# An up projection by Strassen's seven block products, summed on in PSUM, in a hybrid retention and convolution layer

**Profile.** One profiled execution on the slowest core, in us unless ns is written; L12 is line 12 of the kernel. 1 busy time (PEld: TensorE's weight loads), 2 busy tenths in 40 slices (PEclk: granted clock), 3 DMA queues, 4 the chain that ended last, 5 costly groups with the idle time before them and its releaser, 6 DMA issues.

```text
span 1595.1 us, 27092 instructions; the slowest of 8 cores (1587.9 to 1595.1 us)
## 1 busy us (share of the span) xinstructions
PE 1560.0 (98%) x9033; PEld 865.0 (54%) x9118; DVE 825.8 (52%) x1528; ACT 426.0 (27%) x857; POOL 257.2 (16%) x468
## 2 busy tenths in 40 slices
PE   4999999999999999999999999999999999999997
PEld 2555556655664455555665566444555566556653
DVE  2566673257322766677424732276666852473226
ACT  1455521112110055552211211005555211121100
POOL 1122211012110222221101210022222110121101
PEclk9999999999999999999999999999999999999999
DMA  9966696569962699669665996369999987578622
GB/s 190 146 94 98 99 202 103 92 111 165 174 100 52 132 183 209 123 119 200 106 102 106 152 179 107 53 132 172 205 125 146 143 173 111 86 126 159 103 44 79
DMA packets 87782, 207.45 MB, mean 130 GB/s; under 512 B 32992, under 2 KB 34656, under 8 KB 87648
## 3 DMA queue, kind: packets, MB, share of 16 engines
q0 software_dynamic: 40752, 149.70, 59.2%
q1 hardware_dynamic: 46320, 54.96, 15.1%
q10 hardware_dynamic: 576, 1.05, 0.2%
HBM read 329.11 MB, written 19.96 MB: 219 GB/s over the span
## 4 chain that ended last, share of the span: by engine, by line
PE 92%; DVE 3%; DMA 2%; issue 2%; POOL 1%; DVEq 0%; ACTq 0%; POOLq 0%; SPq 0%
PE P L954 22%; PE P L554 14%; PE P L834 12%; PE P L755 11%; PE P L1013 8%; PE P L856 8%; PE P L519 7%; PE P L920 4%; PE P L708 2%; PE P L642 2%; DMA sb_cst<-cs 1%; PE P L638 1%; POOL sb_stat L892 1%; DMA sb_W<-wb 1%; PE P L602 1%
## 5 line engine op out<-in xcount | busy, mean ns | idle before, releaser
L954 PE MATMUL P<-sb_R,sb_W 128*128 128x384 bf16 x2112 | 345.7, 326 | 0.0
L954 PEld LDWEIGHTS P<-sb_R,sb_W 128*128 128x128 bf16 x2112 | 206.1, 98 | 136.2
L188 POOL DMA_DIRECT2D sb_W<-wb x278 | 152.7, 554 | 760.8 <-PE P L954 283.0
L554 PE MATMUL P<-sb_W,sb_xT 128*128 128x512 bf16 x1076 | 251.7, 379 | 1.5 <-issue 0.4
L755 PE MATMUL P<-sb_xT,sb_W 128*128 128x384 bf16 x1152 | 196.1, 326 | 0.0
L554 PEld LDWEIGHTS P<-sb_W,sb_xT 128*128 128x128 bf16 x1104 | 106.6, 98 | 125.3 <-issue 2.8
L519 PE MATMUL P<-sb_xT,sb_W 128*128 128x384 bf16 x768 | 142.9, 332 | 17.7 <-ACT sb_xT L1054 13.8
L755 PEld LDWEIGHTS P<-sb_xT,sb_W 128*128 128x128 bf16 x1152 | 111.4, 98 | 74.9 <-issue 0.8
L849 DVE TENSOR_TENSOR sb_scr<-P,sb_scr 128x384 f32<-128x384 f32 x96 | 53.4, 557 | 189.5 <-PE P L856 159.7
L959 ACT ACTIVATE sb_scr<-P 128x384 f32<-128x384 f32 x132 | 64.7, 490 | 265.4 <-PE P L954 255.7
L834 PE MATMUL P<-sb_xT,sb_W 128*128 128x384 bf16 x768 | 133.2, 326 | 0.0
(11 more groups left out here) (97 smaller groups left out, 1641.8 us busy)
## 6 DMA issues: line engine op xcount, KB each, us to landing
sb_W<-wb POOLq DMA_DIRECT2D x278, 512.0 KB, 10.9
sb_xres<-xp SPq DMA_DIRECT2D x16, 512.0 KB, 14.3
sb_xres<-sret SPq DMA_DIRECT2D x16, 512.0 KB, 12.7
ss_o<-sb_xres SPq DMA_DIRECT2D x16, 512.0 KB, 13.5
yp<-sb_RA SPq DMA_DIRECT2D x15, 512.0 KB, 4.7
sb_lnp<-lnp SPq DMA_DIRECT2D x12, 512.0 KB, 11.4
sb_xT<-xT POOLq DMA_DIRECT2D x5, 768.0 KB, 13.9
sb_cst<-cs SPq DMA_DIRECT2D x6, 384.0 KB, 10.2
```

The source lines that it names most:

```text
L188: (self.E[q].dma_start_transpose if turn else self.E[q].dma_start)(out=o, in_=i).then_inc(self.dsem[key], 16)
L554: S.pe([(lambda kc=kc: nc.tensor.matmul(P[b][:, :], xtile(s, kc, t), ws[kc // 4][:, kc % 4, :], start=(kc == 0), stop=(kc == 7)), [wc_(s, ...
L954: S.pe([(lambda kc=kc: nc.tensor.matmul(P[b][:, 0:n], w[:, kc, ji * 128:ji * 128 + 128], hT(kc, c0, c0 + n), start=(kc == 0), stop=(kc == 7)),
```

**Old kernel.**

| what | value |
|---|---|
| device time, median of 3 runs | 1596.88 us (1592.21 to 1795.8) |
| time of the profiled execution | 1596.18 us |
| its span on the slowest core | 1595.1 us |
| spans of the 8 cores | 1587.9 to 1595.1 us |
| granted TensorE clock of the cores | 0.996 to 0.999 |
| PE busy | 1560.0 us (98%), 9033 matmuls |
| DVE busy | 825.8 us (52%) |
| ACT busy | 426.0 us (27%) |
| POOL busy | 257.2 us (16%) |
| share of the chain that ended last | PE 92%, DVE 3%, DMA 2%, issue 2%, POOL 1% |
| of it the up projection (L954) | 22% |

**Task.**

```python
# proj = x @ w_in, split into q k v g (retention), cb cc cx (short conv), gr gc (gates)
m = jax.nn.sigmoid(gr) * r + jax.nn.sigmoid(gc) * c
h = layer_norm(DEEPNORM_ALPHA * x + m @ w_o, ln1_g, ln1_b)
a, b = jnp.split(h @ w_up, 2, axis=-1)          # h: (tokens, 1024), w_up: (1024, 2 * 2816)
y = layer_norm(DEEPNORM_ALPHA * h + (jax.nn.silu(a) * b) @ w_down, ln2_g, ln2_b)
```

**Patch.** Groups 6 to 21 are formed as a 2x2 block product. The blocks of h are the two halves of the tokens (384 each) by the two halves of the contraction (4 blocks of 128 each); the blocks of the weights are the a and the b part by the same two halves. `x_sums` forms four sums of blocks of `hT` once a stage (128x1536 elements of bf16 each), `w_sums` four sums of weight blocks for each pair of groups (128x1024 each), all on VectorE, all bf16 in SBUF. `seven` then runs seven products of 4 matmuls of 384 columns for each group, in place of eight. The shared sums are carried on in PSUM: ScalarE copies the bank of the first product into a second bank, and later products accumulate onto it there (two such banks, used in turn, each written once by one matmul at the start of a stage). Five ScalarE operations and four VectorE operations of 128x384 make the two halves of `zT` of a group. The products of neighbouring groups are interleaved by slots, seven a group. The second step of LayerNorm 1 moves from the first six groups into these slots, one tile a pair of groups. The sums use the space of `xT`, so the loads of the next stage's `xT` and states move from before the up projection to after the first unit of the down projection, which is split in two parts. Groups 0 to 5 are as before.

```diff
--- before.py
+++ after.py
@@ -375,6 +375,10 @@
         zloc = [(SET[1], 1536 * i) for i in range(8)] + [(UB, 1536 * i) for i in range(4)] \
             + [(MT, 1536 * i) for i in range(8)] + [(XR, 1536 * i) for i in range(2)]
         zT = [V3(r, o, 1, TS, BF16) for (r, o) in zloc]
+        HALF = TS // 2
+        xsum = [V3(SET[0], 4 * TS * i, 4, HALF, BF16) for i in range(4)]
+        wsum = [[V3(XR, 3072 + 6144 * p + 2048 * i, 4, 256, BF16) for i in range(3)] for p in range(2)]
+        tmp = [V3(XT, 4 * HALF * i, 1, HALF, F32) for i in range(8)]
 
         held = []
         holding = [False]
@@ -966,6 +970,148 @@
                 units.append(u)
             return units
 
+        def tt_op(eng, o, a, b, op, rd, wr):
+            S.op(eng, lambda: (nc.vector if eng == "dve" else nc.gpsimd).tensor_tensor(out=o, in0=a, in1=b, op=op), reads=rd, writes=wr)
+
+        def x_sums():
+            b11, b12, b21, b22 = [(hT((k, k + 4), c, c + HALF), hT.c((k, k + 4), c, c + HALF)) for k in (0, 4) for c in (0, HALF)]
+            t1, t2, t3, t4 = [(v((0, 4)), v.c()) for v in xsum]
+            return [lambda o=o, a=a, b=b: tt_op("dve", o[0], a[0], b[0], ALU.subtract, [a[1], b[1]], [o[1]])
+                    for o, a, b in ((t1, b12, b11), (t3, b22, b12), (t2, b22, t1), (t4, b21, t2))]
+
+        def w_half(s, key, i):
+            o = wslot[s, key] * 4096 + 2048 * i
+            return WR.ap(o, 1024, BF16).rearrange("p (k n) -> p k n", k=4), WR.cells(o, 2048)
+
+        def w_sums(s, jp):
+            def at():
+                a = [w_half(s, ("UA", jp), i) for i in range(2)]
+                b = [w_half(s, ("UB", jp), i) for i in range(2)]
+                return a, b, [(v((0, 4)), v.c()) for v in wsum[jp % 2]]
+
+            def go(o, x, y, op):
+                tt_op("dve", o[0], x[0], y[0], op, [x[1], y[1]], [o[1]])
+
+            def s1():
+                a, b, w = at()
+                go(w[0], b[0], b[1], ALU.add)
+
+            def s2():
+                a, b, w = at()
+                go(w[1], w[0], a[0], ALU.subtract)
+
+            def s3():
+                a, b, w = at()
+                go(b[0], a[0], b[0], ALU.subtract)
+
+            def s4():
+                a, b, w = at()
+                go(w[2], a[1], w[1], ALU.subtract)
+            return [s1, s2, s3, s4]
+
+        def seven(s, js, fills, tail):
+            at = {}
+
+            def put(slot, fn):
+                at.setdefault(slot, []).append(fn)
+            seeds = [bank() for _ in range(2)]
+            for b in seeds:
+                w, wcell = w_half(s, ("UA", js[0] // 2), 0)
+                S.pe([(lambda: nc.tensor.matmul(P[b][:, 0:HALF], w[:, 0, 0:128], hT(0, 0, HALF), start=True, stop=True, skip_group_check=True),
+                       [wcell, hT.c(0, 0, HALF)])], [f"P{b}"])
+            ntmp = [0]
+
+            def new():
+                ntmp[0] += 1
+                return tmp[ntmp[0] % 8]
+
+            def prod(b, w, x, ji, start):
+                cols = slice(ji * 128, ji * 128 + 128)
+                S.pe([(lambda k=k: nc.tensor.matmul(P[b][:, 0:HALF], w[0][:, k, cols], x[k][0], start=(start and k == 0), stop=(k == 3),
+                                                        skip_group_check=True),
+                       [w[1], x[k][1]]) for k in range(4)], [f"P{b}"])
+
+            def hx(k0, c):
+                return [(hT(k0 + k, c, c + HALF), hT.c(k0 + k, c, c + HALF)) for k in range(4)]
+
+            def sx(i):
+                return [(xsum[i](k), xsum[i].c(k)) for k in range(4)]
+
+            def act(o, oc, i, ic, func):
+                S.op("act", lambda: nc.scalar.activation(out=o, in_=i, func=func), reads=[ic], writes=[oc])
+
+            def one(n, j):
+                jp, ji = divmod(j, 2)
+                z = zT[j]
+                B = seeds[n % 2]
+                v = {}
+
+                def sw(i):
+                    return wsum[jp % 2][i]((0, 4)), wsum[jp % 2][i].c()
+
+                def ps(b):
+                    return P[b][:, 0:HALF]
+
+                def p1():
+                    v["A"] = bank()
+                    prod(v["A"], w_half(s, ("UA", jp), 0), hx(0, 0), ji, True)
+                    wdone(s, ("UA", jp))
+                    act(ps(B), f"P{B}", ps(v["A"]), f"P{v['A']}", AF.Copy)
+
+                def p5():
+                    v["F"] = bank()
+                    prod(v["F"], sw(0), sx(0), ji, True)
+
+                def p6():
+                    prod(B, sw(1), sx(1), ji, False)
+                    v["u2"] = new()
+                    act(v["u2"](0), v["u2"].c(), ps(B), f"P{B}", AF.Copy)
+
+                def p2():
+                    A = v["A"]
+                    prod(A, w_half(s, ("UA", jp), 1), hx(4, 0), ji, False)
+                    wdone(s, ("UA", jp))
+                    v["a1"] = new()
+                    act(v["a1"](0), v["a1"].c(), ps(A), f"P{A}", AF.Silu)
+                    rel(A)
+
+                def p7():
+                    prod(B, w_half(s, ("UB", jp), 0), sx(2), ji, False)
+                    wdone(s, ("UB", jp))
+                    v["u3"] = new()
+                    act(v["u3"](0), v["u3"].c(), ps(B), f"P{B}", AF.Copy)
+
+                def c22():
+                    tt_op("dve", v["u3"](0), ps(v["F"]), v["u3"](0), ALU.add, [f"P{v['F']}", v["u3"].c()], [v["u3"].c()])
+
+                def p4():
+                    prod(B, w_half(s, ("UB", jp), 1), sx(3), ji, False)
+                    wdone(s, ("UB", jp))
+                    tt_op("dve", z(0, 0, HALF), ps(B), v["a1"](0), ALU.mult, [f"P{B}", v["a1"].c()], [z.c(0, 0, HALF)])
+
+                def p3():
+                    F = v["F"]
+                    prod(F, sw(2), hx(4, HALF), ji, False)
+                    tt_op("dve", v["u2"](0), ps(F), v["u2"](0), ALU.add, [f"P{F}", v["u2"].c()], [v["u2"].c()])
+                    rel(F)
+                    act(v["u2"](0), v["u2"].c(), v["u2"](0), v["u2"].c(), AF.Silu)
+
+                def z2():
+                    tt_op("dve", z(0, HALF, TS), v["u3"](0), v["u2"](0), ALU.mult, [v["u3"].c(), v["u2"].c()], [z.c(0, HALF, TS)])
+                for off, fn in ((0, p1), (1, p5), (3, p6), (4, p2), (6, p7), (8, c22), (9, p4), (12, p3), (14, z2)):
+                    put(7 * n + off, fn)
+            for n, j in enumerate(js):
+                one(n, j)
+            for slot, fn in fills:
+                put(slot, fn)
+            base = 7 * (len(js) - 1)
+            for off, fn in tail:
+                put(base + off, fn)
+            for slot in sorted(at):
+                run(at[slot])
+            for b in seeds:
+                rel(b)
+
         def fin(s, t):
             ln_apply(t)
             S.dma("sp", f"yo{t}", [(tiles[s][t]["y"], hh(t))], reads=[hh.c(t)])
@@ -1030,6 +1176,25 @@
                         held.append(lambda: fin(s, t))
                 wdone(s, ("D", 5), *[("D", 6 * nh + i) for i in range(5)])
             return u
+
+        def first_down(s, cut):
+            tt = (0, 128)
+            hold = {}
+
+            def part(lo, hi):
+                def u():
+                    b = hold["b"] = hold.get("b", None) if lo else bank()
+                    S.pe([(lambda j=j, key=key: nc.tensor.matmul(P[b][:, :], zT[j](0, *tt), wv(s, key, 4)[:, j % 4, :], start=(j == 0), stop=(j == NJ - 1)),
+                           [wc_(s, key), zT[j].c(0, *tt)]) for j, key in ((j, ("D", j // 4)) for j in range(lo, hi))], [f"P{b}"])
+                    if hi == NJ:
+                        S.op("dve", lambda: nc.vector.scalar_tensor_tensor(out=hh(0, 0, 512), in0=hh(0, 0, 512), scalar=ALPHA, in1=P[b][:, :],
+                                                                           op0=ALU.mult, op1=ALU.add),
+                             reads=[f"P{b}", hh.c(0, 0, 512)], writes=[hh.c(0, 0, 512)])
+                        rel(b)
+                        ln_stats(0, 0)
+                        wdone(s, ("D", 5), *[("D", i) for i in range(5)])
+                return u
+            return [part(0, cut), part(cut, NJ)]
 
 
 
@@ -1149,21 +1314,29 @@
                 return lambda: h_tr(t)
             (gr6, gc6, r6, co6, gr7, gc7, r7, co7) = mg
             def prefetch():
-                if s + 1 < NST:
-                    load_xT(s + 1)
-                    load_Ss(s + 1, 0)
-                    if s == 0:
-                        S.dma("sp", "mask", [(maskt((4, 8)).rearrange("p a b -> p (a b)"), mask_d[:, 512:1024])], writes=[maskt.c((4, 8))])
+                if s == 0:
+                    S.dma("sp", "mask", [(maskt((4, 8)).rearrange("p a b -> p (a b)"), mask_d[:, 512:1024])], writes=[maskt.c((4, 8))])
             run([gr6, gc6, O[0][0], O[0][1], r6, L(0), co6, O[1][0], gr7, O[1][1], L(1), gc7, O[2][0], T(0), O[2][1], r7, co7, L(2), O[3][0], T(1),
                  O[3][1], O[4][0], L(3), O[4][1], T(2), prefetch, L(4), O[5][0], e0[0], O[5][1], e0[1], e0[2], T(3), L(5), e0[3], e0[4], e0[5], T(4),
```

(21 more changed lines are left out.)

**After the run.** Run time went down by 1.2%.

The changed kernel took 1574.85 us (median of 8 runs, 1573.11 to 1801.08) against 1594.81 us before: a ratio of 0.988, 95% interval 0.987 to 0.989, 20 us faster. In some executions of either kernel the cores of a die were granted a lower clock (0.86 to 0.87 in the one of 1801.08 us, against 0.996 to 0.999 elsewhere) and took longer; the ratios, and all times given for the experiments, leave those out. In the profiled executions the median core spans 1570.3 us after and 1589.2 us before, 18.9 us less.

The account below looks back on a forecast made before the run. TensorE was taken to bound the up projection. The sum 1596.9 - 31.4 + 1 (seeding matmuls) + 15 + 3 (waits) gave about 1584 us; as waits might be shorter, the forecast was 1582 us, range 1569 to 1597.

Parts of the forecast that it names:

- the bound (TensorE): Up projection: TensorE idle 0.0 us before its 2112 matmuls, which took 345.7 us, so all work spared there shortens the path.
- the chain of the longest new waits: Up projection: ScalarE copy behind silu, behind VectorE add, behind weight sum and LayerNorm step; 0.8 us per pair, 15 us in all.
- the price of the new waits: Up projection: 15 us for six pairs in each stage, plus 3 us at the ends of the blocks.
- the start of the sum: Whole kernel before the change: 1596.9 us, from which the forecast subtracted and added its terms.
- 31.4 us of its work: Up projection, TensorE: 64 matmuls a stage removed at 0.164 us each, 10.5 us a stage, 31.4 us in three stages.
- The ends of a block: Up projection, where no other product fills the slots: 1 us a stage more, 3 us in all.
- The price of a weight sum: VectorE, up projection: at most 1.28 us a sum, at best half; 8.3 to 10.9 us a pair against TensorE's 9.2.
- the way to 1612 us: Up projection: 1.28 us sums and late xT loads make VectorE the bound, TensorE idle some 8 us a stage; no separate chance.
- The moved loads: Next stage's loads, moved to a stretch where the DMA engines were at 0.05: harmless, no time added.

**Why the prediction was right, and where a term was off.**

The prediction was an estimate of 1582 us, within 1569 to 1597; measured were 1574.85 us. The direction, the bound (TensorE) and the chain of the longest new waits held. The term that was off is the price of the new waits, counted at 18 us in all and measured at 12. Nor are all the waits of the kind that was named: about a third of those within a block came where VectorE was free. Another 2 us lie in the start of the sum, 1596.9 us, where the kernel before took 1594.81 us beside the changed one. The estimate of 1582 us was already 2 us below its own sum of 1584.

**TensorE's columns.** The change forms 16 of the 22 column groups of a stage by seven products of four matmuls in place of eight. It was said that TensorE bounds the up projection and that 31.4 us of its work goes. That is the main cause of the gain: 64 matmuls a stage fewer at 0.1625 us from start to start are 10.4 us a stage, 31.2 us in all. With an eighth product of four matmuls put back in each of these groups, into a bank that nobody reads, all else as in the changed kernel, a stage took 137.3 us, against 130.2 us with seven products and 136.4 us before the change, and the median core 1593.7 us, against 1570.8 us in the changed kernel and 1590.8 us before. The 0.9 us a stage above the kernel before are the two seeding matmuls and the first group's lost slots, so within 0.1 us a stage nothing of the gain is left for another cause.

**What is given back.** A stage, from the last transposes of LayerNorm 1's output to the next stage's first projection, gained 6.2 us and not 10.4 us. The account of a stage: 10.4 us of columns, less 0.3 us for the two seeding matmuls, which write the carried banks once at its start, 0.6 us for the first group, whose slots no neighbour fills, and 3.4 us of waits ahead of p4, the last product onto the carried bank; that makes 6.1 us. The prediction named this chain: p4 waits for a ScalarE copy, the copy stands behind a silu, the silu waits for a VectorE add, and the add waits behind a weight sum and the LayerNorm step. It put 0.8 us on each of six pairs of a stage, 15 us in all (it is 14.4). Measured were 0.42 us in five pairs a stage and 0.13 us in six or seven, and one wait of 0.49 us that stays open: 3.4 us in the first stage and 3.0 us in each of the others, 9.5 us in all. Only the 0.42 us follow the chain that was named. In the trace the LayerNorm step ends 1.4 us after the add's product, p3, is issued (421.81 against 420.40), but an add that finds VectorE free also starts only 0.92 us after it (426.29 against 425.37), so the weight sum and the step together cost the chain 0.4 us and not the step's whole 1.28 us; that margin was counted too small. The ends of a block were put at 1 us a stage; its start showed 0.57, 0.91 and 0.63 us.

**What makes the waits.** With the LayerNorm step left out of the changed kernel the wait of 0.42 us was gone, the one of 0.13 us stayed, and the median core took 5.4 us less. With the weight sums of the last six pairs left out instead, the same wait was gone, and the one of 0.13 us too, 7 us in all. So neither is the cause of the 0.42 us by itself: the add comes late only where both stand ahead of it. With nothing left out, but the silu issued after the copy of the next group, the waits of 0.42 us turned into waits of 0.37 us at another product, p6, five in a stage, and those of 0.13 us went. With the LayerNorm step gone too no wait was left but at the start of the block: a stage took 127.0 us, the median core 1562.1 us. For the longer wait VectorE's lateness is the source, and ScalarE's order is the way by which it reaches TensorE. The wait of 0.13 us is another matter, which the prediction didn't have: VectorE was free, and add, silu, copy and product take 2.73 us in a row where four products take 2.60. Where no weight sum rewrites the b weights the last of these steps takes 0.62 us and not 0.73, and the wait is 0.02 us; a further wait in TensorE's own order of instructions, for weights long loaded, stands at just these places, but that it is the cause wasn't tested by itself. The Trainium skill, "TensorE: Matmul & The Clock Gate", in the table at its head, calls the queues of ScalarE and VectorE strictly first in, first out; the traces agree, as in the changed kernel a copy whose product was issued at 421.05 us starts at 422.80 us, behind a silu before which ScalarE stood idle 1.22 us for VectorE.

**The price of a weight sum.** A sum of 128x1024 bf16 elements on VectorE was bounded between 0.64 and 1.28 us; it took 0.68 us. VectorE's work in a full pair is 4 x 0.68 + 8 x 0.56 + 1.28 = 8.5 us, of some 9.65 us that the pair took, so VectorE wasn't the bound, and the way to 1612 us that rested on sums of 1.28 us did not come about. (Its terms don't agree with each other either: 8 us a stage on top of 1584 us make 1608 us, and sums of 1.28 us overfill a pair by 1.7 us by the prediction's own count, not by 2.5.) The Trainium skill, "VectorE: DVE Perf Modes", in its tier table, has `tensor_tensor` at twice the rate for bf16 in SBUF and at the single rate with PSUM; the trace agrees, 128x1024 in 0.68 us in bf16 and 128x384 from PSUM in 0.55 us.

**The moved loads.** The loads of the next stage's input and states, which now come after the first unit of the down projection, were called harmless. From the second unit of the down projection to the first projection of the next stage it is 28.49 us before and 28.48 us after, while the share of the DMA engines in the stretch from 495 to 520 us rose from 0.05 to 0.53. So they held up nothing there. Moving the loads alone in the kernel before wasn't tried.

What stays open is the spread of the slowest core: it lies 4 us above the median core in the changed kernel, and over 9 us both with the eighth product and in the run with the fewest waits, the silu moved and the LayerNorm step left out. In that run's profile the slowest core waited 7.0 us at the first projection of the values, some 40 us into the kernel, where an ordinary core waited 0.7 us; that is ahead of everything that the change touches. It blurs what the slowest core shows: leaving out the LayerNorm step took 5.4 us off the median core and 7 us off the slowest, and both edits together 8.7 us off the median core and only 3 us off the slowest.

**What to carry to other kernels.**

Where one engine is busy all the time, count what a change spares it and then look, product by product, at the slack of each handoff: here 10.4 us a stage was spared and 3.4 us was lost, most of it in waits of 0.13 and 0.42 us, though VectorE had room on average. When an engine that is no bottleneck gets long operations, place them where no short one that feeds a chain comes next; two of them together can make the chain late where each alone did not. Add up the steps of the chain too: one with nothing in its way can be longer than its slack, as the 2.73 us against 2.60 were here. Judge changes of a few microseconds by a stage's length or the median core, and don't add up the busy time of matmul groups that alternate between tiles.

**What the runs showed of the hardware.**

- Products of four matmuls into alternating banks, each with waits of its own, ran at 0.65 us each, with no gap between them (0.1625 us for a matmul of 384 columns), the same as the runs of eight before; the granted clock stayed at 1.00, the upper of its two levels of 1.2 and 2.4 GHz.
- A ScalarE copy of 128x384 from PSUM took 0.482 us into PSUM and 0.485 us into SBUF; the silu from SBUF to SBUF took 0.523 us.
- From the issue of a product of four matmuls to the start of a VectorE add that waits for it, with VectorE idle, it was 0.92 us, of which 0.65 us is the streaming; from there to the silu 0.65 us, from the silu to the next copy 0.43 us, and from that copy to the waiting product 0.62 or 0.73 us.
- TensorE added correctly onto sums that ScalarE had copied into a bank, after one seeding matmul a stage and bank. The Trainium skill, "PSUM — Partial Sum Buffer", in the section on PSUM as the matmul accumulator, says that only TensorE's instructions change the marks by which a matmul adds or overwrites; no run here left the seeding out.
